# PE's expert sums and the fetches behind them placed one slot later in a PEER kernel

## Chip, cores and metric

One core of a Trainium2 chip runs the whole program. The metric is device time in microseconds (us) of one execution, the median over several runs. The engines are called PE (TensorE), DVE (VectorE), ACT (ScalarE), POOL (GpSimd) and SP (SyncE), as the profile has them.

## The reference, cut to what matters

One decoder layer over 1024 prompt tokens and 32 sample tokens. The first part (here the front) is a projection, windowed attention, an RWKV-7 recurrence, two gated branches and an output projection. Its result goes into a PEER feed-forward part (here the experts): for each token and each of 8 heads, 16 experts are found by a product-key search, and each one's row of 2 x 1024 numbers is read from memory.

```python
q = (xt @ w_query).reshape(PEER_BLOCK, PEER_HEADS, 2, D_KEY_HALF)
s = jnp.einsum("thcd,hcnd->thcn", q, sub_keys)
...
idx = jnp.take_along_axis(cand_i, best_pos, axis=-1)
gate = jax.nn.softmax(best_s, axis=-1)
u = expert_u[idx]
v = expert_v[idx]
act = jax.nn.gelu(jnp.einsum("thkd,td->thk", u, xt), approximate=False)
return jnp.einsum("thk,thkd->td", gate * act, v)
```

All of it is in float32.

## The kernel before

**Two programs at once.** Tokens lie on the 128 partitions, a tile being 128 tokens. The front goes through five blocks of 1, 2, 2, 2 and 1 tiles (the last with the 32 sample tokens too), and in each block through stages: norm, proj, att, (datt), el, ch, (dec), out, merge, op, qy. Stage qy computes the queries and scores from which the experts of the block are found. While the front works on block q, the experts of block q-1 are computed. The front of the first block stands alone; behind the front of the last, expert work alone is left.

**Slots.** The experts' work is cut into units of one tile and one head, 66 in all, and a unit into 8 slots of two rows, 528 slots. A row here is a block of 128 gathered rows, one for each token: 128 x 2048 float32, 1 MiB. Row kk passes four engines:

- POOL fetches it (line 2073) into one of RING = 10 buffers `ring`. Before that it waits until row kk-10 has been summed, by PE or DVE, whoever owned it (line 2071). Slot s fetches rows 2s+8 and 2s+9.
- DVE forms the dot product of the first half with the token (line 2199): slot s does rows 2s and 2s+1.
- ACT, at slot s, applies gelu to the dots of rows 2s-2 and 2s-1 (line 2252), multiplies by the gate (2256), and for a row that PE owns writes a 128 x 128 diagonal of the weights (2268) into one of 4 buffers, after PE has summed its row four back.
- The sum: PE multiplies the diagonal with the second half and adds into `acc` in PSUM (line 2301, four matmul records a row), or DVE multiplies and adds into `y_dve` (line 2098). At slot s both do rows 2s-2 and 2s-1. `owner(kk)` gives one row of two to PE in most stages, seven of eight in att, el, datt, norm and out, and where no front is left; 654 rows are PE's and 402 DVE's.

At the end of a tile PE adds `y_dve` into `acc` (line 2310) and DVE reads the total (line 2223, in `finish_dve`), which the next tile's first sum on PE waits for.

**Order.** Each engine runs one program, in order. It is made when the kernel is built: the experts' and the front's programs are generators that yield a position and then issue instructions. `interleave` goes through the experts' positions, which are counted in slots; at each it first issues all of the front's work that is due by `reached(slot)`. `reached` is a table by hand (`pace`), which says how far the front shall be at each slot. So an instruction of the experts at slot s + 0.5 stands in its engine's program behind the front work that is due by s + 0.5 and ahead of all later front work. The places used by the experts: DVE's dots at s and s + 0.25, its sums at s + 0.5 and 0.6, ACT's gelu at s and diagonals at s + 0.25, PE's sums at s + 0.5 and the tile's last at s + 0.8, POOL's fetches at s + 0.5, and `finish_dve` at s + 0.5 or 0.6 of the slot behind the tile.

`stage_at(slot)` names the stage of the front that stands beside a slot, or None behind the front. By it the slots run beside: the first block's qy 0 to 3; the second block's stages 4 to 59; the third block's 60 to 184 (proj 62 to 78, att 79 to 96, el 97 to 102, ch 103 to 141, qy 168 to 184); the fourth's 185 to 314 (proj 186 to 202, att 203 to 221, el 222 to 227, ch 228 to 266, qy 294 to 314); the fifth's 315 to 449 (att 330 to 343, ch 356 to 382, dec 383 to 405, qy 427 to 449); nothing from 450.

**Stage ch** is the recurrence, in chunks of 64 tokens, 39 positions each and two chunks a tile. In a chunk PE, ACT and DVE hand small matrices to each other through five levels (lines 989 on PE, 1379 on ACT, 998 and 999 on PE, 1720 on DVE). POOL builds the operands of the next chunk with eight multiplications (line 1933) at positions 26 to 28 of the chunk.

The functions that the diff touches:

Of the kernel before, what the change touches and what calls it, by code (L numbers as in the profile page):

```python
# [93 lines left out]
def lengths(q):  # L94
    n = BLOCK_TILES[q]
    return dict(zip(NAMES, (10, 66, 32 * n + 6, 30 * last(q), 45, 78 * n + 4, 60 * last(q), 15, 56, 40, 84)))
# [49 lines left out]
def reached(slot):  # L146
    for (s0, p0), (s1, p1) in zip(PACE, PACE[1:]):
        if slot < s1:
            return p0 + (p1 - p0) * (slot - s0) / (s1 - s0)
    return END + 1  # L150


def stage_at(slot):
    at = reached(slot)
    if at >= END:
        return None
    return max((start, name) for q, table in enumerate(START) for name, start in table.items()
               if start <= at and lengths(q)[name])[1]
# [14 lines left out]
def scored(u):  # L173
    q = block_of(u // PH)
    return START[q]["qy"] + 10 * (u % PH if u < TILES * PH else HU * (u - TILES * PH + 1) - 1)
# [23 lines left out]
def scores_due(u):  # L199
    slot = max(RANKED[u - 2][0] + 1.5, RANKED[u][0] - 2.0)  # L200
    while reached(slot) < scored(u) + 12 and slot < RANKED[u][0] - 0.25:
        slot += 0.25
    return slot


MIXES = {"proj": "pe dve pe dve pe dve pe dve", "merge": "pe dve dve pe dve dve pe dve",
# [5 lines left out]
@functools.lru_cache(None)  # L212
def owner(kk):
    u, k = divmod(kk, TOPK)
    if u % PH == 0 and k < 4 or u >= TILES * PH and u % 2 == 0 and k < 4:
        return "pe"
    return MIXES.get(stage_at(kk // 2 + 1), CALM).split()[k % 8]
# [5 lines left out]
def owned(name, kk):  # L223
    return sum(n <= kk for n in OWN[name])


def tile_of(u):
    return min(u // PH, TILES)


def first_owned(name, kk):
    m = tile_of(kk // TOPK)
    return not any(tile_of(n // TOPK) == m for n in OWN[name] if n < kk)
# [24 lines left out]
class Program:  # L258
# [1729 lines left out]
    def scores_sp(self, e):  # L1988

        def score_rows(u):  # L1990
            if u < TILES * PH:
                q, h = block_of(u // PH), u % PH
                e.wait_ge(self.s_out[h % 2], 16 * self.stored(q, h))
            else:
                for z in range(2):
                    e.wait_ge(self.s_out[z], 16 * self.stored(NBK - 1, HU * (u - TILES * PH) + 2 + z))
            if u >= 2:
                e.wait_ge(self.keys_used, u - 1)
            e.dma_start(self.sc[:, u % 2, :, :].rearrange("p a k -> p (a k)"), self.s_d[u]
                        ).then_inc(self.sc_in[u % 2], 16)  # L2000

        yield 0.0
        score_rows(0)
        yield 0.7
        score_rows(1)
        for u in range(2, NU):
            yield scores_due(u)
            score_rows(u)
# [53 lines left out]
    def experts_pool(self, e):  # L2062

        def fetch(kk):
            u, k = divmod(kk, TOPK)
            if k == 0:
                e.wait_ge(self.idx_by, u + 1)
            if kk >= RING:
                name = owner(kk - RING)
                of = {"pe": self.pe_acc, "dve": self.dve_acc}[name]  # L2070
                e.wait_ge(of, owned(name, kk - RING))
            e.sem_inc(self.passed, 1)
            e.indirect_dma_start(out=self.ring[:, kk % RING, :], out_offset=None, in_=self.i["uv"],  # L2073
                                 in_offset=bass.IndirectOffsetOnAxis(ap=self.idx[:, u % AHEAD, k:k + 1], axis=0)
                                 ).then_inc(self.uv_in[kk % RING], 16)

        yield 0.0
        for kk in range(RING):
            fetch(kk)
        for s in range(1, NSLOT + 1):  # L2080
            yield float(s)
            for kk in (2 * s + RING - 2, 2 * s + RING - 1):
                if kk < NU * TOPK:
                    yield s + 0.5
                    fetch(kk)

    def accumulate(self, e, kk):
# [198 lines left out]

    def experts_pe(self, e):
        for s in range(1, NSLOT + 1):
            yield float(s)
            for kk in (2 * s - 2, 2 * s - 1):  # L2290
                u = kk // TOPK
                n = P if u < TILES * PH else TS
                if owner(kk) == "pe":
                    yield s + 0.5
                    at = owned("pe", kk)
                    first = first_owned("pe", kk)
                    if first and tile_of(u):
                        e.wait_ge(self.x2_by, tile_of(u))
                    e.wait_ge(self.diag_by, at)
                    for d in range(2):  # L2300
                        z = e.matmul(self.acc[0:n, d, :], self.diag[:, (at - 1) % 4, 0:n],  # L2301
                                     self.ring[:, kk % RING, D + d * 512:D + (d + 1) * 512], start=first, stop=False)
                    z.then_inc(self.pe_acc, 1)
            if s % (PH * SLOTS) == 0 and s <= TILES * PH * SLOTS or s == NSLOT:
                kk = 2 * s - 1
                yield s + 0.8
                e.wait_ge(self.dve_acc, owned("dve", kk))
                places = self.ident[:] if n == P else self.fold[:]
                for d in range(2):
                    z = e.matmul(self.acc[0:n, d, :], places, self.ya[:, d * 512:(d + 1) * 512], start=False,  # L2310
                                 stop=True)
                z.then_inc(self.tile_done, 1)
# [128 lines left out]
```

## Time and profile before

| | us |
|---|---|
| median of 3 runs | 4112.22 |
| lowest and highest run | 4112.18, 4130.07 |
| the profiled execution | 4113.99 |
| its span | 4112.1 |
| PE, DVE, ACT, POOL busy in it | 3197.3, 2885.7, 1477.3, 1489.6 |
| DMA: moved | 1379.87 MB, of it 1107.36 MB by the fetches' queue |

The span goes from the first to the last instruction on the core; the rest of the execution's time lies around it. Busy time of PE is modelled from the matmuls' issue, and register, semaphore and DMA-issuing instructions do not count as busy, other than the issue of an indirect fetch on POOL. The DMA share is the mean busy share of the core's 16 DMA engines. In a row of waits the time is what the engine stood idle ahead of instructions of that line, put down to the instruction that ended it.

### The profile page before, as it was taken

To read this page: it belongs to the slowest core of one execution; us is meant where nothing else is said; L and a number is where in the kernel's file an instruction comes from. 1 tells how busy PE (TensorE), PEld (TensorE's weight loads), DVE (VectorE), ACT (ScalarE), POOL (GpSimd) and SP (SyncE) were. 2 spreads that over 40 slices of the span, in tenths; PEclk is the share of its full clock that TensorE was granted. 3 is DMA by queue.
4 is the path that set the end of the run, shared out by engine and by line. 5 is a ranking of instruction groups with operands and counts; after the bars stand their busy time and mean duration, and the time that the engine had idled before them with its cause. 6 is when DMAs were issued, how large, how long until landed. Compare 5 with 4: busy or idle time off the path is not lost. (4 is left out here: it accounts for less than half of the span.)

```text
span 4112.1 us, 43359 instructions
## 1 busy us (share of the span) xinstructions
PE 3197.3 (78%) x13269; PEld 2095.0 (51%) x13269; DVE 2885.7 (70%) x5996; ACT 1477.3 (36%) x3912; POOL 1489.6 (36%) x1346
## 2 busy tenths in 40 slices
PE   6766868886986988877888988857668878867666
PEld 5755547755643656455535666535235546432221
DVE  2423667646796989767887998667768777687676
ACT  3212443332354334423462345223442335233232
POOL 0101153112345643232346633323445452334443
PEclk8988989998998999988998999989788889998888
DMA  4167745789997899998998999999968989999998
GB/s 149 47 248 288 262 173 188 267 298 369 369 396 272 334 359 387 398 413 326 399 374 312 380 387 419 396 366 382 369 254 347 375 341 383 387 420 421 413 421 334
DMA packets 262970, 1379.87 MB, mean 336 GB/s; under 512 B 33913, under 2 KB 70521, under 8 KB 126402
## 3 DMA queue, kind: packets, MB, share of 16 engines
q0 software_dynamic: 152064, 1107.36, 67.3%
q1 hardware_dynamic: 110674, 269.74, 17.7%
q8 instruction: 106, 1.74, 0.2%
q14 instruction: 126, 1.03, 0.1%
HBM read 1345.31 MB, written 32.70 MB: 335 GB/s over the span
## 5 line engine op out<-in xcount | busy, mean ns | idle before, releaser
L2073 POOL DMA_INDIRECT ring<-in_uv_dram,expert_id x1056 | 1228.1, 1163 | 2468.5 <-PE acc L2301 1406.0
L2301 PE MATMUL acc<-ring,diag 128*128 128x512 f32 (+1 forms) x2616 | 1392.7, 672 | 436.8 <-ACT diag L2268 392.4
L2199 DVE CUSTOM_DVE_ANT_0 ring<-ring,h_tile 128x1024 f32<-128x1024 f32 x1056 | 1290.5, 1244 | 238.6 <-DMA ring<-in_uv_dram,expert_id 153.5
L2301 PEld LDWEIGHTS acc<-ring,diag 128*128 128x128 f32 (+1 forms) x2616 | 515.0, 209 | 1080.8 <-issue 541.0
L2098 DVE SCALAR_TENSOR_TENSOR y_dve<-ring,weights,y_dve 128x1024 f32<-128x1024 f32 x393 | 515.9, 1313 | 106.9 <-ACT weights L2256 97.0
L2252 ACT ACTIVATE acts<-dots 128x2 f32<-128x2 f32 x528 | 107.2, 203 | 693.2 <-DVE dots L2199 602.2
L807 PE MATMUL front<-hT,weights_in 128*128 128x257 f32 (+6 forms) x1600 | 306.9, 349 | 17.8 <-DVE hT L1525 10.5
L807 PEld LDWEIGHTS front<-hT,weights_in 128*128 128x128 f32 (+2 forms) x1600 | 265.7, 191 | 73.0 <-issue 24.9
L1118 PE MATMUL front<-h2T,weights_in 128*128 128x256 f32 (+2 forms) x1280 | 257.0, 357 | 57.6 <-DMA weights_in<-in_w_all_dram 56.9
L1118 PEld LDWEIGHTS front<-h2T,weights_in 128*128 128x128 f32 x1280 | 223.3, 203 | 99.8 <-issue 79.4
L2256 ACT ACTIVATE weights<-acts,gate 128x1 f32<-128x1 f32 x1056 | 254.1, 288 | 17.4
L2268 ACT ACTIVATE diag<-ident,weights 128x128 f32<-128x128 f32 x629 | 233.2, 391 | 41.8 <-POOLq L562 22.1
L1063 PE MATMUL front<-hT_again,weights_in 128*128 128x256 f32 (+2 forms) x1280 | 240.1, 344 | 10.1 <-DMA weights_in<-in_w_all_dram 9.3
L1063 PEld LDWEIGHTS front<-hT_again,weights_in 128*128 128x128 f32 x1280 | 211.6, 191 | 43.2 <-issue 17.0
L2252 ACT ACT_TABLE_LOAD x143 | 183.5, 1283 | 4.7 <-DVE dots L2199 2.2
L1081 PE MATMUL front<-weights_in,big 128*128 128x512 f32 (+1 forms) x288 | 140.1, 639 | 44.4 <-DMA weights_in<-in_w_all_dram 26.1
L1379 ACT COPY ch_p<-front 128x256 f32<-128x256 f32 x160 | 59.6, 372 | 212.5 <-PE front L989 210.4
L989 PE MATMUL front<-ch_xy,ch_alv 128*128 128x128 f32 x640 | 99.1, 293 | 40.5 <-DVE ch_xy L1720 21.3
L1720 DVE TENSOR_TENSOR ch_xy<-ch_xy,front 128x512 f32<-128x512 f32 (+1 forms) x160 | 96.8, 629 | 47.3 <-PE front L999 47.1
L989 PEld LDWEIGHTS front<-ch_xy,ch_alv 128*128 128x128 f32 x640 | 84.1, 193 | 74.9 <-issue 63.9
L1081 PEld LDWEIGHTS front<-weights_in,big 128*128 128x128 f32 (+1 forms) x288 | 54.1, 195 | 127.9 <-issue 76.4
L999 PE MATMUL front<-ch_xy,ch_p 128*128 128x128 f32 x640 | 118.5, 278 | 0.1
(347 smaller groups left out, 4089.9 us busy)
## 6 DMA issues: line engine op xcount, KB each, us to landing
weights_in<-in_w_all_dram SPq DMA_DIRECT2D x340, 512.0 KB, 8.1
ring<-in_uv_dram,expert_id POOLq DMA_INDIRECT x1056, 10.6
s_unit<-score_rows SPq DMA_DIRECT2D x66, 128.0 KB, 10.0
score_rows<-score_out SPq DMA_DIRECT2D x64, 128.0 KB, 9.4
sub_keys<-in_sub_keys_dram SPq DMA_DIRECT2D x5, 1024.0 KB, 17.3
h_tile<-in_final_g_dram SPq DMA_DIRECT2D x9, 512.0 KB, 7.9
x_rows<-in_x_dram SPq DMA_DIRECT2D x8, 512.0 KB, 12.1
x_rows<-x_rows SPq DMA_DIRECT2D x8, 512.0 KB, 8.4
```

The source lines that it names most:

```text
L807: z = mm(fb[0:rows, m % 4, lo:1 + N], w[:, k, 0:rows], self.hT[:, k, lo:1 + N], start=(k == 0), stop=(k == KT - 1))
L989: z = mm(b_p[h][:, l % 2, :], self.alv[:, (NL * C + n) % 2, l, :], x_of(l), start=True, stop=True)
L1063: z = mm(fb[:, s % FB, 0:N], w[:, at + k, :], of[:, k, 0:N], start=(k == 0), stop=(k == count - 1))
L1081: z = mm(fb[0:n, 2 * tl + d, :], merged[:, k, tl * P:tl * P + n], w[:, d * 512:(d + 1) * 512], start=(k == 0), stop=(k == KT - 1))
L1118: z = mm(fb[:, hc % 2, 0:N], w[:, k, :], self.h2T[:, k, 0:N], start=(k == 0), stop=(k == KT - 1))
L2073: e.indirect_dma_start(out=self.ring[:, kk % RING, :], out_offset=None, in_=self.i["uv"], in_offset=bass.IndirectOffsetOnAxis(ap=self.idx[ ...
L2098: e.scalar_tensor_tensor(out=self.ya[:], in0=v, scalar=w, in1=self.ya[:], op0=ALU.mult, op1=ALU.add).then_inc(self.dve_acc, 1)
L2199: n = e.tensor_tensor_reduce(part, part, self.hrow[:, m % 2, :], 1.0, 0.0, ALU.mult, ALU.add, self.dot[:, z, k:k + 1])
L2252: ch(e.activation(self.act[:, z, ks], self.dot[:, z, ks], ACT.Gelu))
L2256: e.mul(self.wt[:, z, k:k + 1], self.act[:, z, k:k + 1], self.gate[:, z, k:k + 1]).then_inc(self.wt_by, 1)
L2268: e.mul(self.diag[:, (n - 1) % 4, 0:w], places[:], self.wt[:, z, k:k + 1]).then_inc(self.diag_by, 1)
L2301: z = e.matmul(self.acc[0:n, d, :], self.diag[:, (at - 1) % 4, 0:n], self.ring[:, kk % RING, D + d * 512:D + (d + 1) * 512], start=first, ...
```

## The change

A function `late` gives 0.95 where front work stands beside both this slot and the next, else 0. On PE, the sums of slot s go from position s + 0.5 to s + 0.45 + late(s), and a tile's last sum from s + 0.8 to s + 0.48 + late(s); a bare stop at s is dropped. On POOL, the two fetches of slot s go from s + 0.5 to s + 0.5 + late(s). While the front lasts this is s + 1.4, s + 1.43 and s + 1.45. The places of DVE, ACT and SP stay, and so do the ring's size, the owners and all instructions.

```diff
+def late(s):
+    return 0.95 if stage_at(s) is not None and stage_at(s + 1) is not None else 0.0
...
             for kk in (2 * s + RING - 2, 2 * s + RING - 1):
                 if kk < NU * TOPK:
-                    yield s + 0.5
+                    yield s + 0.5 + late(s)
                     fetch(kk)
...
     def experts_pe(self, e):
         for s in range(1, NSLOT + 1):
-            yield float(s)
             for kk in (2 * s - 2, 2 * s - 1):
                 u = kk // TOPK
                 n = P if u < TILES * PH else TS
                 if owner(kk) == "pe":
-                    yield s + 0.5
+                    yield s + 0.45 + late(s)
...
             if s % (PH * SLOTS) == 0 and s <= TILES * PH * SLOTS or s == NSLOT:
                 kk = 2 * s - 1
-                yield s + 0.8
+                yield s + 0.48 + late(s)
                 e.wait_ge(self.dve_acc, owned("dve", kk))
```

## Rows read from the trace of the kernel before

**Rows 1.** the profile page, its head and slices 1 to 40.
```profile
span 4112.1 us, 43359 instructions
...
PE 3197.3 (78%) x13269; PEld 2095.0 (51%) x13269; DVE 2885.7 (70%) x5996; ACT 1477.3 (36%) x3912; POOL 1489.6 (36%) x1346
...
DMA  4167745789997899998998999999968989999998
```

**Rows 2.** stretches of the span; columns as the second line names them.
```profile
core 0: us, PE busy (x) PEld busy (x) DVE busy (x) ACT busy (x) POOL busy (x), PEclk, DMA share, GB/s
290.00:940.00 650.00, 528.44 (x2521) 397.23 (x2522) 374.02 (x750) 222.01 (x532) 165.85 (x156) 0.91 0.68 250
940.00:3700.00 2760.00, 2187.87 (x8810) 1422.53 (x8809) 2137.85 (x4472) 1064.80 (x2830) 1127.19 (x1002) 0.90 0.92 367
3700.00:4112.00 412.00, 275.25 (x491) 93.99 (x489) 292.23 (x593) 117.68 (x390) 172.56 (x150) 0.87 0.97 397
```

**Rows 3.** waits, 940 to 3700 us: waiter, releaser, us in total, times, longest.
```profile
POOL ring L2073 <- PE acc L2301: 1039.4, 291, 25.9
...
PE acc L2301 <- ACT diag L2268: 261.6, 119, 19.6
...
DVE ring L2199 <- DMA ring<-in_uv_dram,expert_id: 41.4, 34, 2.5
```

**Rows 4.** waits in the query stage of the fourth block, 2618 to 2769 us.
```profile
PE acc L2301 <- ACT diag L2268: 46.2, 12, 19.6
```

**Rows 5.** stages proj, att, ch and qy of the fourth block.
```profile
1907.00:2031.00 124.00, 112.89 (x420) 78.00 (x420) 100.72 (x247) 44.02 (x124) 39.62 (x34) 0.97 0.98 387
2031.00:2138.00 107.00, 88.47 (x255) 40.95 (x255) 99.42 (x263) 68.18 (x182) 44.93 (x42) 0.93 1.00 394
2194.00:2411.00 217.00, 196.96 (x1119) 143.09 (x1119) 204.47 (x332) 78.13 (x242) 126.78 (x100) 0.97 0.92 373
...
2618.00:2769.00 151.00, 103.29 (x395) 71.38 (x393) 103.73 (x231) 41.63 (x130) 49.03 (x43) 0.86 0.95 389
```

**Rows 6.** timeline 2213.5 to 2233 us, slots 231 and 232 in stage ch.
```profile
2213.90 1.88 PE L2301 MATMUL acc<-ring,diag 128*128 128x512 f32 x4
...
2216.59 0.94 POOL L2073 DMA_INDIRECT ring<-in_uv_dram,expert_id  x1 [1.59 <-PE acc L2301]
...
2217.84 1.04 POOL L2073 DMA_INDIRECT ring<-in_uv_dram,expert_id  x1 [0.31 <-issue]
...
2219.17 1.88 PE L2301 MATMUL acc<-ring,diag 128*128 128x512 f32 x4
...
2221.86 0.94 POOL L2073 DMA_INDIRECT ring<-in_uv_dram,expert_id  x1 [2.99 <-PE acc L2301]
...
2230.29 1.74 DVE L2199 CUSTOM_DVE_ANT_0 ring<-ring,h_tile 128x1024 f32<-128x1024 f32 x1
...
2231.96 1.74 DVE L2199 CUSTOM_DVE_ANT_0 ring<-ring,h_tile 128x1024 f32<-128x1024 f32 x1
```

**Rows 7.** fetches of line 2073 issued in stage ch, 2194 to 2411 us.
```profile
DMA to landing us min/median/max: 5.5/9.8/16.1
```

**Rows 8.** timeline 2329 to 2348.5 us, GpSimd at the third chunk boundary.
```profile
2329.63 1.06 POOL L2073 DMA_INDIRECT ring<-in_uv_dram,expert_id  x1 [2.42 <-issue]
...
2330.99 1.49 POOL L2073 DMA_INDIRECT ring<-in_uv_dram,expert_id  x1 [0.30 <-issue]
...
2332.51 2.56 POOL L1933 TENSOR_TENSOR ch_ab<-big,headones 128x256 f32<-128x256 f32 x2
...
2341.69 2.39 POOL L1933 TENSOR_TENSOR ch_vb<-mix_v,headones 128x256 f32<-128x256 f32 x2
...
2344.23 1.24 POOL L2073 DMA_INDIRECT ring<-in_uv_dram,expert_id  x1
...
2346.20 1.22 DVE L2199 CUSTOM_DVE_ANT_0 ring<-ring,h_tile 128x1024 f32<-128x1024 f32 x1
```

**Rows 9.** waits, 3700 to 4112 us, behind the last stage of front work.
```profile
PE acc L2301 <- ACT diag L2268: 119.6, 57, 3.4
```

## Prediction

> **What bounds the kernel now.** I read the page's head and its slices first, then the busy time by stretch, then the waits, and last the timeline of one stage. The head [rows 1] shows no engine near full over the span: TensorE (PE) 78%, VectorE (DVE) 70%. The slices of the DMA engines show what comes nearer: the first eight of 40 stand at 1 to 7 tenths, and from the ninth on nearly all at 8 or 9. The stretches [rows 2] say it in three parts. From 290 to 940 us the expert work runs beside long front stages and DMA is at 0.68. From 940 to 3700 us it is at 0.92 with 367 GB/s. From 3700 us on, where only expert work is left, it is at 0.97 with 397 GB/s. In the last stretch rows are fetched as fast as they come, and the edit does not move anything there.
>
> So the question lies in 940 to 3700 us. There two waits bear on the edit [rows 3]. PE stands idle ahead of its expert sums, waiting for ScalarE's (ACT's) diagonal, 261.6 us in 119 waits; each is a place where an in-order PE holds back front matmuls behind a sum that is not ready. GpSimd (POOL) waits 1039.4 us for these same sums before it may fetch into the buffers that they free. Against that DVE waits only 41.4 us for a fetched row: the ring of ten rows now has enough lead nearly everywhere. The stages of the fourth block [rows 5] show who is full beside it: in proj and att DMA is at 0.98 and 1.00; in ch it is at 0.92 with DVE at 204.47 of 217 us and PE at 196.96; in qy DMA is at 0.95 and both engines near 70%.
>
> **The change part by part.** It removes no instruction and adds none: the 654 rows that PE sums keep their work, and so do 1056 fetches. Only places in two programs move, PE's and POOL's; SyncE's queue is not touched, and the stop at position s that goes had no instruction behind it.
>
> First, PE's sums of slot s move from position s+0.5 to s+1.4 while front work lasts; by the planner's table that is for slots 1 to 448. What they wait for, the diagonal, is then made one slot earlier relative to them. The waits at stake are the 261.6 us less those that gain nothing. In the query stage of the fourth block alone 46.2 us stand in 12 waits, one of them 19.6 us [rows 4]; ACT, DVE and DMA are stuck together there, so I count little of it. That leaves 215 us; if the other two query stages of this stretch hold as much between them (an estimate by their like shape), 165 us stand outside all three. Of these a wait is worth its length only if PE is what the front stage waits for and DMA has room. In proj and att, DMA has none [rows 5]: what PE gains is given back as a wait for bytes. In ch the sum stands while DVE is busy at 94%. I take a quarter: 40 us, with bounds of 10 (only stages with DMA room) and 110 (two thirds of them). The same move frees PE of waiting for DVE's addition at the end of a tile (line 2223), and puts the last sum of a tile (s+0.8, now s+1.43) right ahead of that addition (s+1.5), which waits for it, 7 times. One sum of 1.88 us [rows 6] at each end bounds both: 13 us either way. They oppose each other, and I take nothing.
>
> Second, the fetches of slot s move from s+0.5 to s+1.45, as they must, since they wait for the sums. The rows they bring are read by DVE at slot s+4. The lead in the programs falls from 3.5 slots to 2.55. What that means in time is read in ch [rows 6]: the sum of slot 231 starts at 2213.90, the fetches that it frees go out at 2216.59 and 2217.84, and DVE reads the rows at 2230.29 and 2231.96. The gaps are 13.70 and 14.12 us. A fetch lands 9.8 us after issue (median of this stage, 5.5 at least) [rows 7], so 3.9 us are to spare. The next sum starts at 2219.17, a slot of 5.27 us; 0.95 of it is 5.0 us. The new gaps are 8.7 and 9.1 us, that is 1.1 and 0.7 us short. What is late then is DVE's dot product; queued behind it on DVE stand the front's masks and subtractions, and PE's next matmuls of the stage and ACT's gelu wait for these. The stage would settle where the gap is 9.8 us again. The gap is the lead in slots times the slot's length less a constant, 3.5 x 5.27 - 13.70 = 4.74 us; 2.55 p - 4.74 = 9.8 gives p = 5.70 us, 0.43 us more per slot. The planner gives ch 39 + 39 + 27 slots in the last three blocks, 105 in all: 45 us if the landing time stays at 9.8, nothing if a thinner queue lands rows in under 8.7. I take 15.
>
> The Trainium skill (DMA: Bandwidth & Descriptors, section "Anatomy of one DMA") fits a fetch as about 2.0 us plus bytes over 436 GB/s. By that a row block of 1 MiB would land in about 4.4 us, an estimate from its figures, the lead of 8.7 us would do and this term would be nothing; the row, with 5.5 us at best and 9.8 in the middle, decides against it here. The same page's rules for kernel authors say to issue a DMA early and wait on it late, which is the direction that this edit gives up.
>
> Third, POOL's own front work. At a chunk boundary of ch it does eight multiplications in a row, from 2332.51 to 2344.08 [rows 8], 11.6 us. Now the two fetches of slot 252 stand ahead of them (2329.63, 2330.99). By the planner's positions they come to stand behind them: 103.2 becomes 107.0 in units from the stage's start, and the multiplications sit at 104 to 106. So they go out where the next pair does today, 2344.23 and 2345.78, and land about 9.8 us later, at 2354.0 and 2355.6; DVE reads the first of these rows at 2346.20 today. It would be 7.8 us late. Such boundaries with a scarce ring: three in each of the third and fourth blocks, one in the last, 7. At 7.8 us that is 55 us. Landings in 5.5 us, the least of the stage, would still come 3.5 us late; with a little of that absorbed the low end is 20 us. DVE is 94% busy in ch [rows 5], so its stall is nearly all on the path. I take 5 us each, 35.
>
> Fourth, att, dec and the query stages. The slots there take about as long as in ch (att of the fourth block: 107 us for 19 slots, 5.6 us each), and the landing times are no shorter. In the query stages DMA is nearly full and the ring's reserve is spent when they end; one slot less of reserve, the 2 MiB that take 5 us at 397 GB/s [rows 2], is lost once per block, three times. With att at 0.2 us for 52 slots and as much again for dec I take 10 + 5 + 15 = 30, bounds 0 and 62 (0.43 us for 52 + 23 slots, and 10 per block).
>
> The sum is -40 + 0 + 15 + 35 + 30 = +40 us. The bounds all at once would be -110 - 13 + 0 + 20 + 0 = -103 and -10 + 13 + 45 + 55 + 62 = +165 us. The profiled execution has 4113.99 us over a span of 4112.1 and becomes 4154; the median of the runs, 4112.22, stands 1.8 below it, so 4152.
>
> **The rivals.** *Relief wins* (faster). PE's waits of 261.6 us shrink by two thirds, 110 us outside the query stages, and the rows still come in time because the landing time falls with a thinner queue: DMA's minimum in ch is 5.5 us, under the 8.7 us of the new lead. Chunk boundaries cost their low 20 us and the fourth part 25. That gives 4112 - 110 + 45 = 4047 at best, and 4112 - 80 + 45 = 4077 with half of the waits gone. It decides the sign if a slot's row lands in under 8.7 us. For it speaks that DVE waits just 41.4 us today; against it that DMA is at 0.98 to 1.00 in the stages that hold much of the relief. By the fit of the Trainium skill cited above (DMA: Bandwidth & Descriptors) this would be the outcome.
>
> *Hidden anyway* (no change). DMA sets the pace: 367 GB/s against 397 in the tail is all the room there is, the relief is turned into waits for bytes and the ring's reserve just suffices: 4100 to 4130.
>
> *The diagonal becomes the bound* (clearly slower). ACT has four diagonal buffers and waits for the sum four back. In att seven rows of eight are PE's, so four back is two slots; today that sum stands 1.75 slots ahead in program order, then 0.85, about 5 us. If PE lags ACT by more, ACT stops, and with it the evictions of the front and the next diagonals. Added to my sum at 1 us for each of the 52 att slots and some for el and dec: 4220. In ch PE has one row in two, so it does not touch it.
>
> **How the numbers follow.** My forecast of a thin ring, 4130 to 4200, gets 0.48; relief 0.26 (4047 to 4091, likeliest 4077); hidden 0.18; the diagonal 0.08. The likeliest gives 4152. A measurement of this kernel tells 0.5%, 21 us, from no change. Faster gets 0.26, same 0.20 (with the low edge of my own case), slower 0.54. The range takes in relief but for its best quarter, and reaches up over my own case and most of the diagonal's, without all bounds at once: 4065 to 4225; the likeliest one's own is 4130 to 4200.
>
> **What the new profile would show.** Right in step one: PE idle before line 2301 from the diagonal falls from 261.6 us to under 100 in the front's stretch, with the tail's 119.6 us [rows 9] as before. Right in step two: DVE's wait for ring rows rises from 41.4 us to 100 or more, most of it in ch and att, and the landing-to-read reserve is gone; the slot in ch grows from 5.27 us. Right in step three: at the 7 boundaries the fetches issued before the multiplications now follow them, and a DVE wait of 4 to 8 us comes some 10 us after. Wrong would be: the landing time in ch falls to 8 us and DVE's wait stays small (relief), or a new ACT wait on line 2301's sums (the diagonal). The forecast also fails if DVE's waits for rows rise while the front's own chain still hides them.

## The result, and the profile after

Over all runs the kernel after takes 4103.4 us (median of 15, 4090.6 to 4110.48), the kernel before 4113.33 (median of 15, 4101.56 to 4130.07). The ratio is 0.9968 [0.9958, 0.9978]: 0.3% or about 13 us faster, less than the 0.5% that was set as the bound of no change. The forecast was 4152, slower; the time lies in its range of 4065 to 4225 and on the other side of no change from its sign. (9.9 us is the difference of the medians, 13 us what the ratio gives.) The 10 to 13 us are what two larger effects leave over.

The profiled execution of after took 4104.47 us, its span 4102.6. Lines stand three or four further down in it (2301 is 2304, 2073 is 2077, 2199 is 2203, 2268 is 2272, 1933 is 1937). First the page's head and its DMA slices, for [rows 1]:

```profile
span 4102.6 us, 43359 instructions
...
PE 3199.2 (78%) x13269; PEld 2126.9 (52%) x13269; DVE 2894.5 (71%) x5996; ACT 1476.5 (36%) x3912; POOL 1511.7 (37%) x1346
...
DMA  4167745778997899999988899999979899999998
```

The stretches of after, with the columns of [rows 2]:

```profile
940.00:3700.00 2760.00, 2185.45 (x8801) 1442.91 (x8799) 2152.20 (x4484) 1066.90 (x2833) 1152.93 (x1007) 0.88 0.92 369
3700.00:4102.00 402.00, 263.60 (x470) 89.43 (x468) 281.38 (x566) 112.25 (x376) 163.74 (x144) 0.87 0.96 395
```

Nothing in the averages says where time moved. The waits of after from 940 to 3700 us do, beside [rows 3]; each row is waiter, releaser, us in total, times, longest:

```profile
POOL ring L2077 <- PE acc L2304: 1116.6, 276, 29.2
...
DVE ring L2203 <- DMA ring<-in_uv_dram,expert_id: 169.0, 117, 5.7
...
ACT diag L2272 <- PE acc L2304: 65.6, 26, 12.4
...
PE acc L2304 <- ACT diag L2272: 62.2, 27, 7.1
```

PE's wait for the diagonal fell from 261.6 to 62.2 us, as the edit intended. DVE's wait for fetched rows rose from 41.4 to 169.0. A new wait of ACT for PE's sums stands at 65.6. Waits are no times of the kernel, though. I therefore cut both traces at the starts of the experts' gelu, one per slot, and took the time of each front stage from these (us; third, fourth, fifth block):

| stage | before | after | change |
|---|---|---|---|
| proj | 114.4, 123.6, 114.5 | 111.7, 120.2, 99.0 | -2.7, -3.4, -15.5 |
| att | 107.2, 107.6, 95.1 | 107.4, 117.1, 96.2 | +0.2, +9.5, +1.1 |
| el | 64.3, 55.2, 49.4 | 58.9, 52.4, 45.5 | -5.4, -2.8, -3.9 |
| ch | 237.5, 217.3, 145.9 | 240.3, 240.9, 152.2 | +2.8, +23.6, +6.3 |
| merge, 3rd and 4th | 115.2, 122.5 | 110.3, 114.6 | -4.9, -7.9 |
| dec, op, 5th | 169.9, 59.8 | 166.4, 54.8 | -3.5, -5.0 |
| qy | 142.4, 151.6, 135.1 | 138.3, 150.4, 142.9 | -4.1, -1.2, +7.8 |

When slot 60 begins after is 5 us ahead, and behind slot 450 both kernels take about 399.5 us up to the last gelu. So the edit gains in proj, el, merge and the last op, and loses in ch, above all in the fourth block, in att of the fourth block and in the last qy. The stages of the fourth block named for before in [rows 5]: proj, att, ch and qy of after, and behind them the fifth block's proj.

```profile
1890.00:2010.00 120.00, 111.30 (x415) 78.71 (x416) 100.13 (x245) 43.87 (x123) 38.94 (x34) 0.97 1.00 405
2010.00:2127.00 117.00, 99.18 (x256) 48.41 (x255) 100.21 (x265) 68.67 (x183) 46.42 (x42) 0.83 0.91 360
2180.00:2421.00 241.00, 201.15 (x1128) 148.93 (x1128) 207.37 (x332) 77.90 (x244) 128.12 (x102) 0.92 0.87 339
...
2621.00:2771.00 150.00, 105.66 (x394) 73.48 (x392) 104.74 (x232) 41.65 (x131) 46.48 (x42) 0.84 0.97 394
2779.00:2878.00 99.00, 80.67 (x407) 60.16 (x406) 80.19 (x207) 40.70 (x116) 49.09 (x83) 0.94 1.02 417
```

Two of them matter below. In proj the DMA engines now move 405 GB/s where [rows 5] have 387 at a share of 0.98: that stage was not full. In att 256 matmuls, 255 before, keep PE busy for 99.18 us in place of 88.47, at a granted clock of 0.83 in place of 0.93.

### The profile page after: what moved, and what is told of

Same layout as the page of the kernel before. It is cut to its first block, busy times and chain, and to the rows that moved or that the text cites. A ratio compares the mean times of both kernels' runs of the same rounds, so it can differ in the third digit from the quotient of the medians.

```text
span 4102.6 us, 43359 instructions
## 1 busy us (share of the span) xinstructions
PE 3199.2 (78%) x13269; PEld 2126.9 (52%) x13269; DVE 2894.5 (71%) x5996; ACT 1476.5 (36%) x3912; POOL 1511.7 (37%) x1346
## 3 DMA queue, kind: packets, MB, share of 16 engines
q8 instruction: 106, 1.74, 0.2%
## 4 chain that ended last, share of the span: by engine, by line
PE 35%; DMA 25%; DVE 16%; issue 9%; POOL 5%; ACT 3%; SPq 1%; DVEq 0%; POOLq 0%; ACTq 0%
DMA ring<-in_uv_dram,expert_id 16%; PE acc L2304 11%; DMA weights_in<-in_w_all_dram 5%; PE front L811 5%; PE front L1067 5%; DVE ring L2203 5%; PE front L1122 3%; DVE y_dve L2102 3%; POOL ring L2077 2%; PE front L1085 2%; DMA score_rows<-score_out 2%; PE front L792 1%; PE front L993 1%; DMA s_unit<-score_rows 1%; PE front L1003 1%
## 5 line engine op out<-in xcount | busy, mean ns | idle before, releaser
L2077 POOL DMA_INDIRECT ring<-in_uv_dram,expert_id x1056 | 1231.3, 1166 | 2421.8 <-PE acc L2304 1511.0
L2304 PE MATMUL acc<-ring,diag 128*128 128x512 f32 (+1 forms) x2616 | 1351.7, 657 | 277.4 <-ACT diag L2272 183.9
L2272 ACT ACTIVATE diag<-ident,weights 128x128 f32<-128x128 f32 x629 | 235.0, 391 | 89.6 <-PE acc L2304 65.6
L1003 PE MATMUL front<-ch_xy,ch_p 128*128 128x128 f32 x640 | 119.8, 281 | 0.1
## 6 DMA issues: line engine op xcount, KB each, us to landing
ring<-in_uv_dram,expert_id POOLq DMA_INDIRECT x1056, 11.7
```

The costliest lines, as they stand in the source:

```text
L2272: e.mul(self.diag[:, (n - 1) % 4, 0:w], places[:], self.wt[:, z, k:k + 1]).then_inc(self.diag_by, 1)
```

## The experiments

Fifteen kernels ran in four groups; each ratio is to the kernel before in the same group of runs (medians 4115.23, 4114.33, 4113.56 and 4113.85). "Late" means a place moved by 0.95 of a slot.

### Which half of the edit, and in which stage

**e1_fetch_only**: fetches late, PE's sums not.

```diff
-                    yield s + 0.45 + late(s)
+                    yield s + 0.45
...
-                yield s + 0.48 + late(s)
+                yield s + 0.48
```

> Only POOL's fetches go to s+1.45; PE's sums stay at s+0.5 and a tile's last at s+0.8 (their places of before, up to 0.05). Theory A (the result is relief on PE minus a thinner ring, two effects near each other in size): without the relief the price of the late fetch stands alone, some 50 to 80 us, 4165 to 4195 us; DVE's wait for rows is at or over the 282 us that the changed kernel has over the whole span. Theory B (DMA bytes set the pace and neither place matters much): 4105 to 4120.

Measured: 4111.06 us, 0.9988 [0.9975, 1.0002]. This lies in the range of Theory B, and fetches that stand one slot later seemed to cost nothing. As e9 shows below, this kernel holds a second change, which costs 43 us by itself, so the range was met by luck.

**e2_not_ch_att** and **e3_only_ch_att**: the edit whole, outside ch and att in the one, only beside them in the other. The diff is that of e2; e3 has the two values the other way round.

```diff
+    beside = (stage_at(s), stage_at(s + 1))
+    return 0.0 if None in beside or "ch" in beside or "att" in beside else 0.95
```

> The change as it is, but late(s) is 0 where ch or att stands beside slot s or s+1. Theory A: ch of the last three blocks takes 34 us more after the change and att 11 us more, by the two traces, and this is given back: about 4103 - 45 = 4058 us. Theory B (what a stage loses the next gains, as bytes set the pace): within 10 us of the changed kernel, 4095 to 4110.

> The opposite half: late(s) is 0.95 only where ch or att stands beside slot s or s+1. Theory A: 4113 + 45 less a little relief, 4145 to 4158 us. Theory B: 4105 to 4120. If the parts add, the differences to the kernel before of this run and of e2 sum to the change's -10 us.

Measured: e2 4085.2 us, 0.993 [0.9911, 0.995]; e3 4188.02 us, 1.0174 [1.0153, 1.0195]. The signs are apart as the stage table has them, but both lie some 30 us above Theory A, and the -30 and +73 us do not add up to after's -10. Both keep sums at s + 0.45 and a tile's last at s + 0.48 where they are not late, and in e3 such stages lose by themselves: proj of the fourth block takes 139.4 us there, 123.6 before.

**e4_half**: late by half a slot in place of 0.95.

```diff
-    return 0.95 if stage_at(s) is not None and stage_at(s + 1) is not None else 0.0
+    return 0.5 if stage_at(s) is not None and stage_at(s + 1) is not None else 0.0
```

> late(s) is 0.5 instead of 0.95 everywhere. Theory A: the diagonal is ready only 2 to 5 us after PE comes to the sum in most waits, so half a slot (2.7 us) takes most of the relief, and the lead of 3 slots keeps the gap in ch at 11 us, over the landing time: faster than both, 4070 to 4090. Theory B: between the two, 4103 to 4113.

Measured: 4102.48 us, 0.9967 [0.9954, 0.9981], as after. Att of the fourth block is at 112.7 us, between before's 107.6 and after's 117.1; ch at 239.9 is as long as with the full move. So half of the move does not leave half of the loss in ch, which speaks for an order that flips and against a lead that grows short by degrees. Theory A, which had half of the move as the best of both, is out.

### The chunk boundaries of ch

**e5_after_spread** and **e6_before_spread**: POOL's eight multiplications are spread over the chunk, in after and in before.

```diff
-                    yield A + 26
-                    for _ in build(c + 1, C + 1):
-                        yield A + 28
+                    yield A + 8
+                    for n, _ in enumerate(build(c + 1, C + 1)):
+                        yield A + 14 + 6 * n
```

> The changed kernel, with POOL's eight multiplications for the next chunk of ch spread over the chunk (pairs at positions 8, 14, 20 and 26 of it instead of all at 26 to 28), so that no run of 11.6 us stands ahead of a pair of fetches. Theory A (in ch the change loses by fetches that fell behind these multiplications, 24 us in the fourth block, 6 and 3 in the others): 30 us less than the changed kernel, 4070 to 4080. Theory B (ch loses by the ring's shorter lead between chunk boundaries too, or by something else of the sums' place): within 10 us of the changed kernel.

> The same spreading in the kernel before. Theory A: there the fetches behind the multiplications were late by less, and a smaller gain stays, 0 to 15 us: 4098 to 4113; if it gains as much as in the changed kernel, the spreading is simply good by itself and says nothing of the change. Theory B: no difference, 4113.

Measured: e5 4084.18 us, 0.9933 [0.9919, 0.9947]; e6 4115.09, 0.9996 [0.9984, 1.0009]. The same edit gains 19 us behind the late places and nothing before them: the third and fourth ch take 227.6 and 231.2 us in e5, 240.3 and 240.9 in after. The timeline of POOL in after at the third boundary, beside [rows 8]; columns are start, duration, engine, line, and in brackets the idle time before with what ended it:

```profile
2328.65 1.05 POOL L2077 DMA_INDIRECT ring<-in_uv_dram,expert_id  x1 [2.44 <-PE acc L2304]
2330.00 1.49 POOL L2077 DMA_INDIRECT ring<-in_uv_dram,expert_id  x1 [0.30 <-issue]
2331.52 2.56 POOL L1937 TENSOR_TENSOR ch_ab<-big,headones 128x256 f32<-128x256 f32 x2
...
2340.72 2.39 POOL L1937 TENSOR_TENSOR ch_vb<-mix_v,headones 128x256 f32<-128x256 f32 x2
2343.26 1.24 POOL L2077 DMA_INDIRECT ring<-in_uv_dram,expert_id  x1
2344.81 0.98 POOL L2077 DMA_INDIRECT ring<-in_uv_dram,expert_id  x1 [0.30 <-issue]
```

And what DVE does behind it:

```profile
2349.47 1.22 DVE L2203 CUSTOM_DVE_ANT_0 ring<-ring,h_tile 128x1024 f32<-128x1024 f32 x1 [4.15 <-DMA ring<-in_uv_dram,expert_id]
...
2352.53 1.22 DVE L2203 CUSTOM_DVE_ANT_0 ring<-ring,h_tile 128x1024 f32<-128x1024 f32 x1 [1.83 <-DMA ring<-in_uv_dram,expert_id]
```

Two fetches leave behind the block of multiplications, at 2343.26 and 2344.81. DVE is released at 2349.47, 6.2 us after the first of them, having stood 4.15 us for a row, and stands 1.83 us for the next. Slot by slot, ch of the fourth block loses in steps: 4.8 us at slot 238, 6.6 at 249, 6.1 at 257, 3.6 over 260 and 261. The plain slots between are as long as before: 239 to 245 take 37.5 us against 38.0, and 252 and 253 5.3 us each in both. The first three steps come four slots behind the three boundaries, where the rows fetched there are read. In this trace six waits of DVE for rows, in pairs at just these places, add up to 16.4 us of the 17.3 that it waits for rows in the stage (before: 1.3).

The third block's ch shows the same waits, 15.5 us, behind its first two boundaries. It lost only 2.8 us in all, as other slots of it grew shorter; the spreading brings it 10 us below before.

**e7_before_ring9**: before with a ring of nine rows, which takes away half a slot of lead.

```diff
-RING = 10
+RING = 9
```

> The kernel before with nine row buffers instead of ten, so every fetch waits for the sum nine rows back: half a slot of lead gone with all places as they were. Theory A (the ring's lead is scarce in ch, att and qy, and late sums cost by it): the wait of VectorE for rows up from 41 us to 100 or more in 940 to 3700 us, and 30 to 60 us slower outside the tail, with a slower tail besides (it is bound by the fetches, 5.06 us a slot): 4150 to 4200. Theory B (lead to spare): under 4125.

Measured: 4128.97 us, 1.0041 [1.0028, 1.0055], DVE's wait for rows (290 to 3700 us) from 55.4 to 114.7 us. So 59 us more of DVE's waiting cost 15 us. That lies between the two theories and near the second: the lead is not scarce through the stages. In ch of the fourth block the loss is 3.2 us, and slot 257, behind the third boundary, holds all of it.

### The diagonals

**e10_diag6**: after with six buffers for diagonals in place of four.

```diff
-self.diag = sb("diag", P, 4, P)
+self.diag = sb("diag", P, 6, P)
...
-                        if n > 4:
-                            e.wait_ge(self.pe_acc, n - 4)
+                        if n > 6:
+                            e.wait_ge(self.pe_acc, n - 6)
```

> The changed kernel with six diagonal buffers instead of four. ACT's wait of 65.6 us for PE's sums ahead of the diagonal, which the kernel before has not, goes to under 15 us. Theory D (the diagonal holds back a part of the gain, in att above all): 4085 to 4095, att of the fourth block back to 108 us. Theory A alone: the wait goes and the time stays, 4100 to 4105.

Measured: 4105.25 us, 0.998 [0.9968, 0.9992]. ACT's wait for PE's sums is gone from the trace, and no time with it: att of the fourth block takes 119.8 us (after 117.1), ch 242.1. That wait, though new, held up nothing.

### The small moves

**e9_places**: the kernel before, with sums at s + 0.45 in place of 0.5 and a tile's last at s + 0.48 in place of 0.8, nothing late. **e15_tile_end**: of these only the last sum of a tile, at s + 0.5.

```diff
-                    yield s + 0.5
+                    yield s + 0.45
...
-                yield s + 0.8
+                yield s + 0.48
```

> late(s) is 0 everywhere: only the small moves of PE's sums from s+0.5 to s+0.45 and of a tile's last from s+0.8 to s+0.48 are left. Theory A: nothing, 4108 to 4118, and the fetch-only kernel is then a clean test of the late fetch. Theory C: they shift PE past single pieces of front work (some ten places by the order of the instructions) and cost 10 us or more, as in stage proj of the fourth block of the fetch-only kernel and of the one with ch and att alone, 15 us each; then 4123 or more.

> The kernel before with one move: a tile's last sum on PE from s+0.8 to s+0.5. Theory F (of the 43 us that the small moves cost, the most is where less front work stands between this sum and the next tile's first, so that PE stands idle for VectorE's addition, as in proj of the fourth block): 4125 to 4150. Otherwise the sums' move by 0.05 is the cause and this stays at 4113.

Measured: e9 4156.76 us, 1.0106 [1.0089, 1.0122]; e15 4121.25, 1.002 [1.0006, 1.0034]. A place a few hundredths of a slot earlier can change an order. PE's timeline of before at the end of a tile in proj (line 2310 is the tile's last sum, line 807 front work, line 2301 the next tile's first sum):

```profile
1958.65 3.64 PE L807 MATMUL front<-hT,weights_in 128*128 128x257 f32 x16
1962.13 1.88 PE L2310 MATMUL acc<-y_dve,ident 128*128 128x512 f32 x4
1963.85 3.65 PE L807 MATMUL front<-hT,weights_in 128*128 128x257 f32 x16
1967.33 3.59 PE L2301 MATMUL acc<-ring,diag 128*128 128x512 f32 x8
```

and of e9_places:

```profile
1959.23 1.88 PE L2310 MATMUL acc<-y_dve,ident 128*128 128x512 f32 x4
1960.95 3.64 PE L807 MATMUL front<-hT,weights_in 128*128 128x257 f32 x16
1968.41 5.34 PE L2301 MATMUL acc<-ring,diag 128*128 128x512 f32 x8 [3.82 <-DVE x L2223]
```

In before sixteen front matmuls stand on either side of the tile's last sum. In e9 the last sum stands ahead of the first sixteen, and the next tile's first sum ahead of the second. The result of the first sixteen so reaches DVE later, and DVE's addition, queued behind the work on that result, starts 9.7 us after the slot's sum in place of 8.0. PE, which has one group of sixteen less to do meanwhile, stands bare for 3.82 us. The eight matmuls behind it take 5.34 us in place of 3.59, at a granted clock of 0.72 from 1968 to 1974 us where before has 1.00 from 1967 to 1971. Such places do not hold 43 us: all of PE's waits for this addition are 16.8 us in e9 and 14.1 in before. Of e9's loss e15 shows 8 us; how the other 35 arise is open, but for their place (proj +15.8 and -4.2 in the fourth and fifth block, el +6.6 in the fourth, dec +5.5, ch +4.7 in the third; the profiled execution took 4141.89 us, so the stages hold 28 of the 43).

With e9 as its base, e1 says something else: the late fetch takes 4157 to 4111.

**e14_fetch_pure**: the late fetch again, with PE's places exactly those of before.

```diff
-                    yield s + 0.45 + late(s)
+                    yield s + 0.5
...
-                yield s + 0.48 + late(s)
+                yield s + 0.8
```

> Only POOL's fetches go to s+1.45; every place on PE is that of the kernel before (s+0.5 and s+0.8). Theory E (new, from the runs so far: a fetch at s+0.5 that waits for a sum holds back POOL's own front work of stage el, and a later place frees it; the fetch-only kernel was 45 us faster than the kernel with late(s) = 0 and the same places on PE): faster than before by 20 to 45 us, 4070 to 4095, with el 5 to 8 us shorter in each of the last three blocks. Theory A (a late fetch thins the ring): slower, 4140 or more. Theory B: 4113.

Measured: 4080.49 us, 0.9911 [0.9891, 0.9932]: 33 us faster than before, 23 faster than after. The waits of e14, 940 to 3700 us:

```profile
POOL ring L2077 <- PE acc L2304: 907.4, 264, 25.5
...
PE acc L2304 <- ACT diag L2272: 246.0, 124, 17.0
...
DVE ring L2203 <- DMA ring<-in_uv_dram,expert_id: 56.8, 52, 4.0
```

PE's waits stand nearly as before, so this gain is not the relief of PE. DVE's wait for fetched rows hardly rises, from 41.4 to 56.8 us, where after has 169.0: a fetch that waits for its sum in any case goes out little later when only its place is later. What shrank is POOL's wait for the sums, from 1039.4 [rows 3] to 907.4 us. Where it goes is seen in el, where POOL has the front's work. POOL's timeline in el of the fourth block, before:

```profile
2149.34 1.57 ACT L1354 ACTIVATE el_a<-front,pair_par 128x256 f32<-128x256 f32 x4
...
2152.14 2.00 POOL L2073 DMA_INDIRECT ring<-in_uv_dram,expert_id  x1 [3.17 <-PE acc L2301]
2154.44 1.11 POOL L2073 DMA_INDIRECT ring<-in_uv_dram,expert_id  x1 [0.30 <-issue]
2155.60 2.32 POOL L1900 TENSOR_SCALAR el_t<-el_a,pair_par,omka 128x256 f32<-128x256 f32 x4
...
2160.43 1.01 ACT L1359 COPY mix_rk<-front 128x1024 f32<-128x1024 f32 x1 [7.06 <-POOL big L1904]
```

and in e14:

```profile
2130.62 1.57 ACT L1358 ACTIVATE el_a<-front,pair_par 128x256 f32<-128x256 f32 x4
2132.30 5.30 POOL L1904 TENSOR_SCALAR el_t<-el_a,pair_par,omka 128x256 f32<-128x256 f32 x4 [2.22 <-ACT el_a L1358]
...
2140.11 1.01 ACT L1363 COPY mix_rk<-front 128x1024 f32<-128x1024 f32 x1 [5.46 <-POOL big L1908]
```

In before POOL stands 3.17 us for a sum of the experts, issues two fetches, and only then begins the front's line 1900, 4.7 us after ACT has made its input (2149.34 + 1.57); ACT and DVE wait in turn. In e14 it begins that line (1904 there) 0.1 us after its input, at 2132.30. Not all of it is won, as the line takes 5.30 us there in place of 2.32, for a reason that stays open: ACT's copy comes 7.9 us after the input in place of 9.5, 1.6 us of the 4.0 by which this el is shorter. The three el stages take 64.3, 55.2 and 49.4 us in before, 57.7, 51.2 and 44.4 in e14.

**e16_fetch_el** and **e17_fetch_not_el**: as e14, the fetch late beside el alone, and everywhere else.

```diff
+    beside = (stage_at(s), stage_at(s + 1))
+    return 0.95 if "el" in beside else 0.0
```

> The kernel before, with POOL's fetches at s+1.45 only where el stands beside slot s or s+1; every place on PE as before. Theory E (el's chain on POOL is what the late fetch frees: 16 of 31 us by the stages of the pure fetch run, and most of the rest follows from an earlier start of the rows): 4085 to 4098. If its gain comes from elsewhere (the fence at a stage's end, POOL's loads in other stages, or chance in proj of the last block, 13 us): 4105 to 4115.

> The complement: fetches late everywhere beside the front but not beside el. Theory E: little is left, 4100 to 4115, and el of the last three blocks takes 64, 55 and 49 us as in the kernel before. Otherwise 4080 to 4095.

Measured: e16 4087.74 us, 0.9932 [0.9916, 0.9947]; e17 4094.63, 0.995 [0.9931, 0.9968]. The 24 slots at and beside el give 26 of the 33 us; all others together give 19, more than Theory E left them. The two make more than the whole, so they overlap: el is worth 26 us when it comes alone and 14 when it comes last, and its share can't be told closer. In e16 the three el stages are 18 us shorter themselves. In e17 the gain lies in att of the third block (100.2 for 107.2 us), the last proj (102.5 for 114.5) and qy (136.5 for 142.4 in the third block); what frees these was not traced, and the last proj also moves to 105.3 in e6, whose time is that of before.

### Both halves, each where it gains

**e13_mix**: fetches late but beside ch, sums late but beside att and ch, places of before where nothing is late. **e18_mix_qy**: e13 with the sums early beside qy too. The diff is that of e18; e13 lacks `or "qy" in beside`.

```diff
+def late(s):
+    beside = (stage_at(s), stage_at(s + 1))
+    return 0.0 if None in beside or "ch" in beside else 0.95
+
+def late_sum(s):
+    beside = (stage_at(s), stage_at(s + 1))
+    return 0.0 if "att" in beside or "qy" in beside else late(s)
...
-                    yield s + 0.5
+                    yield s + 0.5 + 0.9 * (late_sum(s) > 0)
...
-                yield s + 0.8
+                yield s + 0.8 + 0.63 * (late_sum(s) > 0)
```

> Each part where the stages of the runs so far say that it gains: sums late except beside att and ch, fetches late except beside ch, and the places of before (s+0.5, s+0.8) where late is not used. Theory E with what is left of A in ch: below e2's 4085, since att keeps only the late fetch and the small moves are undone: 4060 to 4080. If stages don't add, 4085 to 4100.

> The mixed kernel (sums late except beside att and ch, fetches late except beside ch) with the sums early beside qy too, since qy of the last block takes 8 us more wherever sums are late. If stages add: 4066 - 8 = 4058, with qy of the last block at 135 us. If the early sums hold back PE in the other two qy stages or move the cost to a neighbour: 4062 to 4075.

Measured: e13 4066.84 us, 0.9881 [0.986, 0.9902]; e18 4061.68, 0.9874 [0.9854, 0.9895]. They are not told apart, and both beat before by 1.2% and after by about 0.9%. In e18 att of the fourth block takes 106.6 us, ch 217.3, proj of the fourth 120.5: the gains of after without these two losses. The third loss stays. The last qy takes 142.5 us in e18, where 135 was expected if its own late sums were the cause; before has 135.1 and after 142.9. So what lengthens it comes from ahead of it. From dec to op the last block takes 9.2 us less in after than in before, and its qy gives 7.8 of them back. Att of the fourth block in e18:

```profile
1990.00:2097.00 107.00, 84.91 (x256) 40.93 (x254) 100.66 (x264) 62.22 (x176) 47.10 (x40) 0.94 1.02 415
```

Sums late with the fetches early wasn't tried, so what the late sums do is read from after against e14: +23 us in all, of it -5.1 and -2.8 in the fourth and fifth proj, -7.6 in merge of the fourth block and -3.5 in the third's, -4.9 in dec, -8.5 in the last op; against +4.3 and +9.4 in att of the third and fourth block, +17.3 and +6.2 in the last two ch, +7.7 in the last qy. These add up to +12; the rest is spread in small amounts.

Between e14 and after stand the small moves too. Against e1, which has them and differs from after in the late sums alone, after is 8 us faster (4103.4 for 4111.06): there the late sums also undo what the small moves cost in proj of the fourth block (139.0 to 120.2). Which of +23 and -8 is the price of late sums is thus a matter of the base. What both comparisons show is where they lose: att of the fourth block (+9.4 and +9.5), ch of the fourth (+17.3 and +11.7) and the last qy.

## Why the prediction missed its sign

**What bounds the kernel.** The reading of DMA was too strong. "In proj and att, DMA has none" took a share of 0.98 at 387 GB/s as full. After the edit the same proj runs at 1.00 and 405, the next one at 1.02 and 417, and att of e18 moves 415 GB/s at 1.02 where [rows 5] have 394 at 1.00. A share of 0.98 was no ceiling: the rate in GB/s, held against the best stage of the same kernel, would have said that 5% or more were left.

**Step one, relief of PE (-40).** The wait fell further than the test set for it, 261.6 to 62.2 us against "under 100", and the tail's stayed:

```profile
PE acc L2304 <- ACT diag L2272: 121.7, 56, 3.5
```

against 119.6 in [rows 9]. In time, after against e14, the stages that gain (proj, merge, dec and op, 3 to 9 us each) make 32 us together where 40 were forecast. That sum takes only stages that gain, and the last qy gives 8 of it back, so it is the most that can be said for the term. From 940 to 3700 us after has 184 us less of this wait than e14, and takes 23 us more time. The term for the tile's end, 0 within 13 us, could not be told apart in after; that place alone costs 8 us (e15) when nothing else moves, and moved the other way.

**Step two, the lead in ch (+15): nothing between the boundaries of the fourth block.** Its plain slots are as long as before, where 0.43 us more was reckoned for each. This is the answer for the fetches issued in ch of the fourth block in after: DVE's waits for their rows (us, times), and the landing, 9.8 in the median of [rows 7]:

```profile
  DVE ring L2203: 17.3, 7
...
DMA to landing us min/median/max: 6.1/9.1/17.5
```

By the fit of the Trainium skill (DMA: Bandwidth & Descriptors, section "Anatomy of one DMA") a row block of 1 MiB would land in about 4.4 us, an estimate from its figures. No fetch of this stage did, in either trace, so it is not by that fit that the term is nothing. DVE waits for rows only 7 times in 39 slots; how the other rows came in time with a gap of 8.7 us against a median landing of 9.1 was not traced fetch by fetch. e7 agrees for this stage, as its loss lies behind a boundary. DVE's waits for rows over all stages met the step's test in sum, 169.0 us against "100 or more", but not in place: ch and att hold 63 of them, the query stages 64. In the fifth block the term may hold: DVE waits 12 times there, 12.7 us in all, and of the 6.3 us that its ch loses the spreading gives back only 0.4.

**Step three, the chunk boundaries (+35): right in its place, 19 us in size, and it takes both halves of the edit.** A wait of 4.15 us for rows stands at the third boundary, the fourth block's ch loses in steps of 4 to 7 us, and spreading the multiplications gives back 12.7 and 9.7 us in the third and fourth ch, 19 us over the kernel, and nothing in before. The step put this on the place of the fetches. In e14 they stand behind the multiplications as well, and this is its stage, with its landing and DVE's waits for it:

```profile
  DVE ring L2203: 5.5, 4
...
DMA to landing us min/median/max: 5.9/10.1/18.7
```

It loses 6.3 us against before in ch of the fourth block (3.7 at slot 249, nothing at 238), where after loses 23.6; in the third and fifth 2.2 and 0.1. So with fetches alone behind the multiplications ch costs 9 us in three blocks, and with the sums late too 33. Of after's 23.6 us some 14 are left with the multiplications spread (231.2 against 217.3); what these are stays open.

**Step four, att, dec and qy (+30).** Att +10.8 over three blocks (forecast 10), dec -3.5 (forecast +5), qy +2.5 in sum (forecast +15). That att meets its number is luck, as the reason given was wrong where it can be tested. Rows are not what is late in att: DVE waits 4.0 us for them there in the fourth block, which loses 9.5. The late place of the fetches is not the cause either: e14 and e1, with the same late fetches, have 107.7 and 107.6 us there, and e1 has the small moves as well. The late sums are the cause, and PE's granted clock is lower beside them (below). In the last qy e14 has 135.2, as before, so there too late sums are the cause, but by e18 not those of qy itself.

**The step that failed** is the one behind the second, third and fourth terms: "the fetches of slot s move from s+0.5 to s+1.45, as they must", for which only losses are counted. What the move frees on POOL has no term; it was put at nothing without a word. [Rows 6] show the first fetch of a pair idle behind a sum (1.59, 2.99 us), and [rows 3] have 1039.4 us of this wait. It was read as the experts' queue waiting. It is an in-order engine waiting, with the front's own POOL work behind. The question put to each added wait, what is queued behind it, was not put to the waits that already stood there and now moved behind the front's work. The missing term is -33 us (e14).

The lost lead is the other half of the error. The step reckoned it from places in the program, for the fetch as for the sum. By the traces the place of the fetch takes little of it, and the time of its sum the most: DVE's waits for rows are 41.4 us in before, 56.8 with late fetches alone and 169.0 with late sums too. Forecast was -40 for relief and +80 for lost lead, +40 together. The late sums give +23 against e14: -32 where they gain most, so some +55 in the rest. The rule of the Trainium skill (DMA: Bandwidth & Descriptors, section "Rules for kernel authors") to issue a DMA early and wait on it late was quoted as speaking against the edit. Here the place in the program was not the time of issue, as the fetch went out when its sum was done. The trace bears out the rule for times: two fetches that went out behind the multiplications had DVE wait 4.15 and 1.83 us. For places it does not. The sum then goes, by the way these kernels were made: -33 for the fetch by itself, +23 for the sums behind it, -10, and the runs have -10 to -13.

**The rivals.** "Relief wins" expected PE's waits to pay; they pay at most 32 us, part of it in a stage said to be full (proj), but the gain that decides the sign was POOL's, which no rival named. "Hidden anyway" has the right time, 4100 to 4130, for the wrong reason: nothing is hidden, e14 and e18 lie 33 and 52 us below. "The diagonal becomes the bound" is struck out: its wait came, 65.6 us in 26 times, and six buffers removed it at no gain.

## What to carry to other kernels

When an instruction that waits is moved in the program of an in-order engine, ask what stood behind it, not only when it goes out itself: here a fetch that waits for a sum cost little later in the program until another long job came in between, and it gave back part of what it had held up. A long wait of one engine that also serves the critical chain deserves a look at the instruction right behind it before it is written off as idle. A shorter wait is no shorter kernel either: 184 us less of PE's waiting came with 23 us more time. And a move of all places by one number mixes stages that gain with stages that lose: here one rule per stage made 1.2% out of 0.3%.

## What the runs showed of the hardware

**A lower granted clock can stand beside the whole loss of a stage.** In att of the fourth block PE did 256 matmuls in 99.18 us at a granted clock of 0.83 (after), and in e14 nearly the same count in 88.73 us at 0.93:

```profile
2012.00:2120.00 108.00, 88.73 (x258) 41.81 (x258) 100.63 (x263) 68.82 (x185) 47.93 (x43) 0.93 0.99 396
```

The stage is 9.4 us shorter in e14, and PE's busy time 10.5. Before and e18 are at 0.93 and 0.94 too. The clock changes between its two levels, 1.2 and 2.4 GHz, within the stage, and more of the stage lies at the lower one in after. That late sums bring both about is shown by e14 and e1 against after; by what order of PE's work is not, and six diagonal buffers do not mend it. Nor is it shown that the clock makes the stage long and not the other way round. In att of the third block the two part: e14 takes 103.1 us at 0.84 and before 107.2 at 0.89. In qy of the fourth block after and before stand at 0.84 and 0.86.

**A DMA share of 1.0 does not mark one rate.** 394 GB/s at 1.00 in att of before [rows 5], 405 at 1.00 in proj of after, 415 to 417 at 1.02. The rate tells more than the share.

**GpSimd's order counts at 37% busy.** Its eight multiplications take 11.6 us in a row, and an indirect fetch holds POOL for 0.93 to 1.97 us, 0.96 in the median of 78 in after's ch of the fourth block. The 1056 fetches, 1.17 us each in the mean, make 1231.3 of its 1511.7 busy us.

**GpSimd's work can lengthen DVE's.** In before DVE's dot product of a row (line 2199) takes 1.22 us in the median of the 985 beside which POOL did no front work, and 1.74 in that of the 32 which ran wholly beside the multiplications of line 1933, as the last two lines of [rows 6] do.
